# Routing block by block in processing order, with the first expert's gather split around the last block's routing

**Trace summary.** The page is one execution under the profiler, slowest core; times in us unless marked ns, Lnnn a source line. Parts: engine busy times, 40 slices in busy tenths (PEclk is TensorE's granted clock), DMA queues, the critical chain, the costliest instruction groups (busy, mean ns, idle before and its releaser), DMA issues.

```text
span 1326.9 us, 15813 instructions
## 1 busy us (share of the span) xinstructions
PE 1289.9 (97%) x6228; PEld 1088.0 (82%) x6229; DVE 1015.8 (77%) x1056; ACT 805.3 (61%) x821; POOL 147.9 (11%) x181
## 2 busy tenths in 40 slices
PE   7999999999999999999999999999999999999995
PEld 7997788888888997878888888888888888888884
DVE  5998533333336798898888889889888888898894
ACT  5573322323224474577777777777777777777772
POOL 2381200000001265210000000000000000000130
PEclk9999999999999999999999999999999999999998
DMA  9235796344332116599999999999999999999991
GB/s 312 106 94 190 263 413 208 127 126 126 126 127 87 64 35 213 190 366 390 393 396 387 390 387 378 386 388 373 383 372 393 387 373 393 384 367 379 390 356 49
DMA packets 179664, 373.73 MB, mean 282 GB/s; under 512 B 7156, under 2 KB 59828, under 8 KB 179590
## 3 DMA queue, kind: packets, MB, share of 16 engines
q1 hardware_dynamic: 168022, 336.31, 69.8%
q0 software_dynamic: 9344, 34.26, 6.8%
q10 hardware_dynamic: 2224, 2.18, 0.5%
HBM read 345.89 MB, written 26.82 MB: 281 GB/s over the span
## 4 chain that ended last, share of the span: by engine, by line
PE 87%; DVE 6%; issue 3%; DMA 1%; SPq 1%; ACT 1%; POOL 0%; DVEq 0%; POOLq 0%; ACTq 0%
PE ps L359 27%; PE ps L361 27%; PE ps L360 27%; PE ps L1751 2%; DVE w_lo L332 2%; PE ps L1574 1%; DMA raw<-in_w_in 1%; SPq L324 1%; DVE ps L1028 1%; DVE a_lo L1052 1%; PE ps L1526 1%; PE ps L1606 0%; PE ps L1699 0%; PE ps L1667 0%; DVE a_lo L1221 0%
## 5 line engine op out<-in xcount | busy, mean ns | idle before, releaser
L332 DVE TENSOR_TENSOR w_lo<-raw,w_hi 128x2048 fp32r<-128x2048 f32 x308 | 704.5, 2291 | 130.1 <-ACT w_hi L674 76.0
L674 ACT ACTIVATE w_hi<-raw 128x2048 fp32r<-128x2048 f32 x264 | 506.1, 1918 | 138.5 <-PE ps L361 136.0
L359 PE MATMUL ps<-w_hi,xT_hi 128*128 128x512 f32 x704 | 279.7, 397 | 0.0
L361 PE MATMUL ps<-w_hi,xT_lo 128*128 128x512 f32 x704 | 274.9, 390 | 0.0
L360 PE MATMUL ps<-w_lo,xT_hi 128*128 128x512 f32 x704 | 274.1, 389 | 0.0
L361 PEld LDWEIGHTS ps<-w_hi,xT_lo 128*128 128x128 f32 x704 | 132.1, 188 | 28.7
L360 PEld LDWEIGHTS ps<-w_lo,xT_hi 128*128 128x128 f32 x704 | 132.4, 188 | 26.1
L359 PEld LDWEIGHTS ps<-w_hi,xT_hi 128*128 128x128 f32 x704 | 132.2, 188 | 25.7
L359 PE MATMUL ps<-w_hi,a_hi 128*128 128x512 f32 x360 | 143.5, 399 | 7.7 <-DVE a_lo L1052 5.6
L361 PE MATMUL ps<-w_hi,a_lo 128*128 128x512 f32 x360 | 142.0, 395 | 0.0
L360 PE MATMUL ps<-w_lo,a_hi 128*128 128x512 f32 x360 | 141.9, 394 | 0.0
(11 more groups left out here) (205 smaller groups left out, 1498.8 us busy)
## 6 DMA issues: line engine op xcount, KB each, us to landing
raw<-in_moe_w_down SPq DMA_DIRECT2D x88, 1024.0 KB, 7.6
raw<-in_moe_w_gate SPq DMA_DIRECT2D x80, 1024.0 KB, 7.7
raw<-in_moe_w_up SPq DMA_DIRECT2D x80, 1024.0 KB, 7.4
raw<-in_w_in SPq DMA_DIRECT2D x12, 1024.0 KB, 8.8
x_rows<-ext POOLq DMA_DIRECT2D x6, 2048.0 KB, 24.6
raw<-in_dense_w_gate SPq DMA_DIRECT2D x11, 1024.0 KB, 5.4
raw<-in_dense_w_up SPq DMA_DIRECT2D x11, 1024.0 KB, 5.3
raw<-in_dense_w_down SPq DMA_DIRECT2D x11, 1024.0 KB, 5.0
```

The costliest lines, as they stand in the source:

```text
L332: dve.tensor_tensor(slot(w_lo, s), slot(raw, s), slot(w_hi, s).bitcast(F32), ALU.subtract)\
L359: pe.matmul(out, lh, rh, start=start, stop=False)
L361: return pe.matmul(out, ll, rh, start=False, stop=stop)
L674: act.activation(slot(w_hi, s), slot(raw, s), ACT.Copy).then_inc(hi_ready[s], 1)
```

**Starting point.**

| what | value |
|---|---|
| median of three runs | 1327.2 us |
| the profiled execution's own time / its span | 1328.97 us / 1326.9 us |
| TensorE (PE) busy | 1289.9 us, 97% |
| VectorE (DVE) busy | 1015.8 us, 77% |
| PE share of the chain that ended last / DVE share | 87% / 6% |
| low part of a weight tile on DVE (L332), mean | 2.291 us |
| logits of one block on PE (L1486) | 1.84 us |
| normalized row block on DVE (L986) | 1.29 us |
| filler matmuls after logits of the last block (L1493, 6) and after the slot count (4) | 1.63 us and 1.17 us |
| PE busy between 580 and 620 us | 40.00 of 40 us |
| data moved between 550 and 555 us | 0 GB/s |

**Reference program.**

```python
def moe_swiglu(h, router_w, router_b, wg, wu, wd):
    logits = jnp.einsum('bld,de->ble', h, router_w).astype(jnp.float32) + router_b.astype(jnp.float32)
    top_v, top_i = lax.top_k(logits, TOP_K)
    top_p = jax.nn.softmax(top_v, axis=-1)
    gates = jnp.sum(jax.nn.one_hot(top_i, N_EXPERTS, dtype=jnp.float32) * top_p[..., None], axis=-2)
    out = jnp.zeros_like(h)
    for e in range(N_EXPERTS):
        out = out + gates[..., e:e + 1].astype(h.dtype) * swiglu(h, wg[e], wu[e], wd[e])
    return out
```

**Patch.** Masks, ranks, logits and slots are kept in processing order (`i`) rather than in block order (`tb`), so that slots are counted sample first; readers of these go through `PLACE`. The count is made in two steps, after the second block's mask (`place_early`) and after the third (`place_last`). Two thirds of `gather` (the first two blocks) are issued between the instructions of the last block's routing, where filler matmuls stood, and one third after it. On DVE, `expert_lo` of tile 3 moves from ahead of the routing to behind the computation of `dest`, and `expert_xT(0, 0)` from behind `dest` to ahead of it. On ScalarE the copies `xt` move ahead of `expert_hi` of tiles 2 and 3.

```diff
-LOGIT_BANK = [0, 6, 2]
+LOGIT_BANK = [0, 6, 7]
+PLACE = [TB_ORDER.index(tb) for tb in range(NTB)]
...
+                    act_xT(act, 0)
                     act.wait_ge(S["wout_used"], 3)
                     expert_hi(act, MAIN[0], 2)
-                    expert_hi(act, MAIN[0], 3)
-                    act_xT(act, 0)
                     act_square(act, n + 1, 1)
                     act_xT(act, 1)
+                    expert_hi(act, MAIN[0], 3)
+                    act_xT(act, 2, (0,))
                     act_square(act, n + 1, 2)
...
+            act.wait_ge(S["dest_ready"], 1)
...
-            expert_lo(MAIN[0], 2)
-            expert_lo(MAIN[0], 3)
-            add(1)
-            mean_square(3, 1)
-            norm_row(3, 1)
-            dve.memset(mask[:, NTB * NE:(NTB + 1) * NE], 0.0)
...
-            dve.wait_ge(S["y_half"], 1)
-            add_half(0)
-            dve.wait_ge(S["rb_loaded"], 16)
-            dve.wait_ge(S["side_loaded"], 16)
...
-            route(0, LOGIT_ORDER[0])
+            def first_onehot(i):
+
+                tb = TB_ORDER[i]
+                return dve.tensor_scalar(onehot[:, tb * P:(tb + 1) * P], iota, post[:, i * NE:i * NE + 1],
+                                         mask[:, i * NE:i * NE + 1], ALU.is_equal, ALU.mult)
+
+            add(1)
+            dve.wait_ge(S["rb_loaded"], 16)
+            dve.wait_ge(S["side_loaded"], 16)
+            route(0, 0)
+            mean_square(3, 1)
+            expert_lo(MAIN[0], 2)
+            norm_row(3, 1)
+            dve.wait_ge(S["y_half"], 1)
+            add_half(0)
+            route(1, 1)
+            dve.wait_ge(S["iota_loaded"], 16)
+            dve.wait_ge(S["pos_early"], 1)
+            link(dve.tensor_scalar(post[:, 0:2 * NE], ps[:, 0, 0:2 * NE], float(CH), None, ALU.mult))
+            first_onehot(0)
+            first_onehot(1).then_inc(S["onehot_early"], 1)
             dve.wait_ge(S["y_blk"], NTB * LAYERS)
             add_half(1)
...
             mean_square(3, 2)
-            route(1, LOGIT_ORDER[1])
-            route(2, LOGIT_ORDER[2])
+            route(2, 2)
             norm_row(3, 2)
...
             dve.wait_ge(S["pos_done"], 1)
...
+            first_onehot(2).then_inc(S["onehot_ready"], 1)
...
+            expert_xT(0, 0)
             n = NTB * NE
             dve.wait_ge(S["e_loaded"], 32)
             dve.tensor_tensor(xrow[:, :], posb[:, 0:n], e384[:, :], ALU.add)
...
             dve.tensor_copy(dest[:, :], dest_f[:, :]).then_inc(S["dest_ready"], 1)
-            expert_xT(0, 0)
+            expert_lo(MAIN[0], 3)
             expert_lo(MAIN[0], 4)
...
+            def gather(blocks, ks):
+
+                pe.wait_ge(S["h_ready"], NTB * 3 + blocks[-1] + 1)
+                pe.wait_ge(S["onehot_early"] if blocks[-1] < 2 else S["onehot_ready"], 1)
+                for k in ks:
+                    for i in blocks:
+                        tb = TB_ORDER[i]
+                        ins = pe.matmul(ps[:, 2 + k // 4, (k % 4) * P:(k % 4 + 1) * P],
+                                        h[:, tb * D + k * P:tb * D + (k + 1) * P],
+                                        onehot[:, tb * P:(tb + 1) * P], start=i == 0 and k % 4 == 0,
+                                        stop=i == NTB - 1 and k % 4 == 3)
+                    if i == NTB - 1 and k % 4 == 3:
+                        ins.then_inc(S["x_turned"], 1)
...
+            def place_early():
+                pe.wait_ge(S["mask_ready"], 2)
...
+            def place_last():
+                pe.wait_ge(S["mask_ready"], 3)
...
                 else:
                     pe_xT(0)
-                pe.wait_ge(S["c_lo"], NTB * l + 2)
-                w_out(1, 1).then_inc(S["y_blk"], 1)
-                if l:
+                    pe.wait_ge(S["c_lo"], NTB * l + 2)
+                    w_out(1, 1, (0,))
+                    pe.wait_ge(S["rw_ready"], 1)
+                    logits(0)
+                    w_out(1, 1, (1,)).then_inc(S["y_blk"], 1)
                     pe.wait_ge(S["c_lo"], NTB * l + 3)
                     w_out(2, 1, (0,), (0,))
-                    pe.wait_ge(S["rw_ready"], 1)
-                    logits(0)
+                    pe_xT(1)
                     w_out(2, 1, (1,), (0,)).then_inc(S["y_half"], 1)
-                    pe_xT(1)
+                    logits(1)
                     w_out(2, 1, (0,), (1,))
-                    logits(1)
+                    pe_xT(2, (0,))
+                    place_early()
                     w_out(2, 1, (1,), (1,)).then_inc(S["y_blk"], 1)
-                    s = MOE_SLOT[0]
-                    pe.wait_ge(lo_ready[s], MAIN[0].uses(0) + 1)
-                    pe_xT(2, (0,))
-                    keep_warm(2, 3, s)
-                    pe_xT(2, (1,))
-                    keep_warm(2, 3, s)
-                    logits(2)
-                    keep_warm(6, 5, s)
+                    gather((0, 1), range(0, 3))
+                    logits(2, (0,))
+                    pe_xT(2, (1,))
+                    gather((0, 1), range(3, 4))
+                    logits(2, (1,))
+                    gather((0, 1), range(4, 7))
+                    place_last()
+                    gather((0, 1), range(7, 8))
...
-            keep_warm(4, 5, MOE_SLOT[0])
-            gather()
+            gather((2,), range(KD))
             mixture(pe, pe_item)
```

More of the change, by code:

```diff
@@ L299, in build @@
             "y_half xt_act xt_dve rw_loaded rw_ready tri_loaded iota_loaded rb_loaded side_loaded "
-            "logits_done lg_ready exp_done mask_ready pos_done cnt_ready "
+            "logits_done lg_ready exp_done mask_ready pos_early pos_done onehot_early cnt_ready "
             "zero_ready zero_stored x_again e_loaded dest_ready x_scattered "
@@ L349, in ht_view, with xt_home @@
             return four[:, :, tb * P:(tb + 1) * P]
+        def xt_home(i, half):
+            return 1 - half if i == NTB - 1 else half
         def ht_psum(tb, half):
@@ L629, in act_hT, with act_xT @@
                    .then_inc(S["hT_hi"], 1)
-        def act_xT(act, i):
-            for half in range(2):
+        def act_xT(act, i, halves=(0, 1)):
+            for half in halves:
                 act.wait_ge(S["ht_done"], ht_count(3, i, half))
-                act.activation(ht_view(xt, TB_ORDER[i], half), ht_psum(TB_ORDER[i], half), ACT.Copy)\
+                act.activation(ht_view(xt, TB_ORDER[i], xt_home(i, half)), ht_psum(TB_ORDER[i], half), ACT.Copy)\
                    .then_inc(S["xt_act"], 1)
@@ L1100, in one_hot @@
                     ins = dve.tensor_scalar(onehot[:, tb * P:(tb + 1) * P], iota,
-                                            posb[:, bass.ds(e + (blk * NTB * NE + tb * NE), 1)], None, ALU.is_equal)
+                                            posb[:, bass.ds(e + (blk * NTB * NE + PLACE[tb] * NE), 1)], None, ALU.is_equal)
                 ins.then_inc(S["onehot_ready"], 1)
@@ L1123, in add_back @@
                     dve.wait_ge(S["x_added"], 18 + tb + 1)
-                dve.scalar_tensor_tensor(out=o, in0=back[j % 2], scalar=gate2[:, NTB * r + tb:NTB * r + tb + 1], in1=o,
+                dve.scalar_tensor_tensor(out=o, in0=back[j % 2], scalar=gate2[:, NTB * r + PLACE[tb]:NTB * r + PLACE[tb] + 1], in1=o,
                                          op0=ALU.mult, op1=ALU.add).then_inc(S["x_added"], 1)
@@ L1134, in add_expert @@
                     dve.scalar_tensor_tensor(out=o, in0=ps[:, 2 + i, :],
-                                             scalar=gate[:, bass.ds(it.e + tb * NE, 1)], in1=o,
+                                             scalar=gate[:, bass.ds(it.e + PLACE[tb] * NE, 1)], in1=o,
                                              op0=ALU.mult, op1=ALU.add).then_inc(S["x_added"], 1)
@@ L1283, in add_half @@
                 dve.tensor_tensor(o, o, ps[:, Y_BANK[TB_ORDER[2]] + dh, :], ALU.add).then_inc(S["x_added"], 1)
-            dve.wait_ge(S["y_half"], 1)
-            add_half(0)
-            dve.wait_ge(S["rb_loaded"], 16)
-            dve.wait_ge(S["side_loaded"], 16)
             def route(place, i):
                 tb = TB_ORDER[i]
-                own = lg[:, tb * NE:(tb + 1) * NE]
-                pair = cmp[:, 2 * tb * NE * NE:2 * (tb + 1) * NE * NE]
+                own = lg[:, i * NE:(i + 1) * NE]
+                pair = cmp[:, 2 * i * NE * NE:2 * (i + 1) * NE * NE]
                 pair4 = pair.rearrange("p (e h j) -> p e h j", h=2, j=NE)
@@ L1303, in route @@
                 link(dve.tensor_tensor(pair, pair, side[:, :], ALU.mult))
-                link(dve.tensor_reduce(rank[:, tb * NE:(tb + 1) * NE],
+                link(dve.tensor_reduce(rank[:, i * NE:(i + 1) * NE],
                                        pair.rearrange("p (e j) -> p e j", j=2 * NE), AXX, ALU.add))
-                dve.tensor_scalar(mask[:, tb * NE:(tb + 1) * NE], rank[:, tb * NE:(tb + 1) * NE], 2.0, None,
+                dve.tensor_scalar(mask[:, i * NE:(i + 1) * NE], rank[:, i * NE:(i + 1) * NE], 2.0, None,
@@ L1310, in _ @@
             add_half(1)
```

(85 more changed lines are left out.)

**Estimate beforehand.** VectorE was taken to bound the kernel from the gather to the first fact, TensorE after it. With the gather's gain spent and 3.9 us added on VectorE, 1327.2 plus about 3.4 gave 1330.6 us, range 1327.0 to 1334.0 us.

**Outcome.** The kernel now needs 0.53% more time.

The change made the kernel slower: 1334.87 us (median of 5) against 1326.87 us, a ratio of 1.0053 with a 95% interval of 1.0041 to 1.0066, that is 5.4 to 8.8 us. The profiled execution took 1333.32 us, its span was 1331.2 us.

A forecast was written before the change was run, and what follows sets the result against it.

The forecast's parts named there:

- within 0.3%: Whole kernel: time stays within 0.3% of before, chance 0.53, against 0.06 for faster and 0.41 for slower.
- VectorE bounds the stretch from the second xT_lo to the first fact, and gets 3.9 us of new work: After the gather: VectorE alone sets the pace until the first fact; dest adds 1.7 us, tile 3's low part 2.2 us.
- The sum, 3.4 us: Whole kernel: 1327.2 us plus about 3.4 us, giving the forecast of 1330.6 us.
- The gather's gain is spent by the later routing of the last block, so the second xT_lo comes as before: Last block's routing: last mask at 556.7 instead of 552.5 us, spending the gather's 3.7 us; second xT_lo ends near 561.9 us.
- TensorE's wait for fact grows from 1.2 to some 4.5 us: Start of the experts: TensorE starts them about 0.8 us sooner or later than before: later; its idle wait becomes some 4.5 us.
- From then on TensorE is full, so what fact loses reaches the end, and no more: From the first fact on: TensorE works without idling, so any loss or gain at fact reaches the end.
- The strongest way to no loss, a sooner second mask and w_out: Last block's routing: both come some 3 us sooner than summed, the gather's gain pays for VectorE's work, about 1327 us.

**Why the prediction had the way right and the size too small.**

The prediction was 1330.6 us, 1327.0 to 1334.0 us, slower by some 3.4 us. Measured were 1334.87 us, 0.9 us above that range and 5.4 to 8.8 us slower than before; most of its weight lay on "within 0.3%", and the change is beyond that.

The main cause of the slowdown: VectorE sets the pace between the second `xT_lo` (the low part of the first expert's rows) and the first `fact` (the expert's first product of gate and up projection, which TensorE waits for), and the change put 3.8 us of work there: `dest`, the rows' addresses, 1.6 us, and one more low part of a weight tile, 2.2 us. In the trace the kernel is 5.1 us behind at the first `fact`, 3.8 us of it by this work, and 7.7 us behind at the end of the first expert, counted from the same instruction ahead of the change; it keeps that loss but for 0.6 us. The 2.6 us behind `fact` have two causes that lie over each other: TensorE's clock is low after its longer wait, and the six stores that spread the rows over the experts start only when `dest` is there and run beside the first new weight loads, which land later.

- *VectorE bounds the stretch from the second xT_lo to the first fact, and gets 3.9 us of new work.* Right. With the second `xT_lo` 1.3 us later, `fact` was 5.1 us later, 3.8 us for this term. Moving only the low part of tile 3 to where VectorE stood idle gave 2.2 us back at `fact` and took the kernel to 1331.57 us; moving only this low part in the kernel before cost 2.2 us at `fact` and took it from 1326.89 to 1329.94 us.
- *The sum, 3.4 us.* By the prediction's own steps it should have been 3.9 us: the second `xT_lo` comes as before, VectorE gets 3.9 us more, and what `fact` loses reaches the end. Where the other 0.5 us went it does not say.
- *The gather's gain is spent by the later routing of the last block, so the second xT_lo comes as before.* Right in kind, off by 1.3 us. The gather's last piece did shrink, from 5.6 to 2.0 us, but the last mask came 5.6 us later instead of the 4.2 us of the sum. What was left out is TensorE's clock: behind waits for the first half of the last block's addition (0.5 us) and for the second mask (0.7 us) it fell to 0.50. In one run with the same routing code the clock stayed at 1.00; there the last mask came 4.0 us later and the second `xT_lo` 0.3 us sooner than before. So the sum of the instructions was sound and the clock made the difference. The drop is not an accident of one profile: of six profiles with the new routing order five show it, of two with the old order none.
- *TensorE's wait for fact grows from 1.2 to some 4.5 us.* Right: 4.1 us.
- *From then on TensorE is full, so what fact loses reaches the end, and no more.* This is the step that failed. Another 2.6 us went in the tiles behind `fact`. Two things stand there at once. The clock is at 0.50 after the wait of 4.1 us; and the gate and up loads beside the stores land after 12.0 and 13.9 us instead of 7.5 and 10.1 us. Filling the wait with idle matmuls kept the clock at 1.00 and gained nothing (1335.69 us): 2.0 us were still lost behind `fact`, and ScalarE waited 13.0 us for loads. With the filler and without the stores, those waits fell to 0.2 us and nothing was lost behind `fact`. So the stores beside the loads cost 2.0 us where the clock is not low. That it is their lateness that does it is argued: with the stores as early as before, and only the low part of tile 3 late, nothing was lost behind `fact`, but that kernel has the old routing order too; and with `dest` put back ahead of `xT_lo` alone the waits for loads did not shrink. The low clock is large enough for the loss as well: in the four profiles with a low clock behind `fact` (the change, the low part of tile 3 in VectorE's idle stretch, `w_out` ahead of the count, `dest` ahead of `xT_lo`) the estimate from the granted clock gives 2.9, 1.7, 1.4 and 1.7 us, and 2.6, 1.8, 2.1 and 1.6 us were lost. Whether it alone, without the stores, would cost as much was not tried and stays open.
- *The strongest way to no loss, a sooner second mask and w_out.* With the last quarter of the projection issued ahead of the early count, the second `xT_lo` was as early as before, yet the kernel took 1333.99 us: VectorE's new work and the loss behind `fact` were still there.

So the terms in the trace are: 1.3 us routing with its clock drop, 3.8 us new work of VectorE, 2.6 us late loads and low clock, together 7.7 us. The prediction had the second, and put the other two at nothing.

On the loads, the Trainium skill ("DMA: Bandwidth & Descriptors", "Queues, rings and completion order") says that each DMA engine takes turns between the queues for which it has work; by that, a store on GpSimd's queue takes its share from a load on SyncE's queue. The traces agree: in the kernel with filler the gate loads landed after 11.8 us beside the stores and after 6.8 us without them.

**What to carry to other kernels.**

Ask of each moved instruction not only who waits for its own result, but which transfers start when it is done, and what they will meet: here ten small operations on VectorE moved behind the gather cost 1.6 us themselves, and moved six stores further into the first weight loads. Before putting work from an engine's full stretch into another, look for the stretch in which that engine stands idle: the same low part of a tile was 2.2 us cheaper there. And where a wait has several causes at once, removing one may gain nothing: with filler matmuls in TensorE's wait for `fact` the clock was back at 1.00 and no time was gained.

**What the runs showed of the hardware that was not expected.**

A wait on TensorE does not cost the same in each execution. In the routing of the last block the clock fell in the profile of the change and held 1.00 in another kernel with the same code there, 1.6 us apart; behind `fact` it fell after a wait of 4.1 us and, with the low part of tile 3 moved into VectorE's idle stretch, after one of 1.9 us, and held after one of 3.4 us in the kernel before with only that low part late.

GpSimd was slower beside VectorE's low parts. Its one-column power, which feeds the second block's normalized rows, took 0.55 us before and 2.53 us after the change (timeline of GpSimd, after):

```profile
539.17 2.53 POOL L1921 TENSOR_TENSOR stat<-stat,mhalf 128x1 f32<-128x1 f32 x1 [14.77 <-DVE stat L981]
...
562.31 2.85 POOL L2034 DMA_INDIRECT x_rows<-ext,dest  x1 [5.01 <-DVE dest L1363]
...
567.57 0.95 POOL L2034 DMA_INDIRECT x_rows<-ext,dest  x1 [0.30 <-issue]
```

It now runs beside a low part of a tile on VectorE (539.01 to 541.29 us) and ends just after it, at 541.70 us; VectorE itself then waits 0.4 us for it. The issues of the indirect stores show the same: 0.95 us at 567.6 us, begun in the gap ahead of the four low parts that start at 568.05 us, and 1.8 to 2.9 us for the other five. The Trainium skill ("SBUF — State Buffer", "SBUF: two separate sides") has VectorE and GpSimd share a pair of ports that one instruction holds to its end; a VectorE instruction with two operands in SBUF, as a low part has, takes it only against a GpSimd instruction that reads SBUF, as the power does. The trace agrees with it in the power's durations; no run here took the low part away from beside the power.
